# Splitting each 8192-byte weight row into two 4096-byte descriptors in a transformer-like trunk on 8 cores

## The chip, the cores and the metric

The kernel runs on all 8 NeuronCores of one Trainium2 chip, every core with its own inputs and without any exchange between cores. The metric is the device time of the slowest core in microseconds (us). The profile is of one execution, on its slowest core, core 2.

## What is computed

One layer of a hybrid trunk on x of 512 x 2048 (float32): an adaLN modulation from a vector c, a recurrent branch (RG-LRU) and a pooling branch merged by sigmoid gates, then a gated MLP of width 5632 with a causal convolution, and a final norm. Cut to what matters here, which is where the weights are used:

```python
mod = silu(c) @ ada_w + ada_b                  # ada_w: 2048 x 12288
z = h @ w_in + b_in                            # w_in: 2048 x 9216
ya = rg_lru(causal_dwconv(x_rnn)) * gelu(g_rnn)
merged = gate_a * (ya @ proj_a) + gate_b * (yb @ proj_b)
x = x + gt1 * (merged @ w_out)
up = causal_dwconv(h2 @ w_up)                  # w_up: 2048 x 11264
x = x + gt2 * ((silu(u_act) * u_lin) @ w_down) # w_down: 5632 x 2048
```

All of it is in float32, and there is one sequence of 512 tokens. Each weight is used once, by few tokens.

## The kernel before

Each core makes 64 of the 512 tokens and reads **all** the weights of the layer for it: 368.41 MB per core over its hardware queue (section 3 of the page). The weights are laid out on the host in **units** of 128 partitions x 2048 float32 (`UNIT` = 2048): one contiguous megabyte of HBM, in which each partition's row is 8192 bytes. `stream()` lists the units in the order in which they are used: the adaLN matrix (`ada`, 96 units), between them the recurrent branch's input weights (`x`, 16 units) and gate weights (`g`, tensor `w_lru`, 8 units of only 1024 elements or 4096 bytes per row), then `gr`, `xp`, `gb`, `ga`, `pb`, `pa`, `wo` and, for the MLP, `ua`, `ul` and `dn` (44 units each; the very last `dn` unit is loaded as two halves, with rows of 4096 bytes).

SyncE (SP) issues every load, in the order of `stream()`, from `load(key)` at L498 to L503. A unit goes to one of up to 11 slots of the tile `raw`; before it is issued, SP waits (`sp.wait_ge(*used(before))`) until the unit that held the slot has been used. The 16 DMA engines of the core work the queue off in order. One `dma_start` is cut by the hardware into one descriptor per contiguous row, so that a unit is 128 descriptors of 8192 bytes, 8 on each of the 16 engines, and each engine adds a 4-byte write to the semaphore `raw_in` at its end.

Behind a load stand, for most units: ScalarE rounds the unit to float32r (`w_hi`, L840), VectorE makes the rest of it (`w_lo`, L1138), and TensorE multiplies in three passes (L568 to L570 and L574 to L576). When TensorE has done so, `unit_done` goes up, and SP may load into the slot again. The `ada` units are used by TensorE and VectorE straight from `raw` (L593, L1152), and the `dn` units by TensorE (L717).

Four other megabyte loads with rows of 8192 bytes are those of x (`xT<-x_t`, L509), issued by a line of their own.

Of the kernel before, what the change touches and what calls it, by code (L numbers as in the profile page):

```python
# [46 lines left out]
HALF = AC // P  # L47


SLOTS = 13  # L50
LATE_HI = 9
G_SLOT = LATE_HI + 1
# [99 lines left out]
def slots():  # L152
# [6 lines left out]
    heads_from = units.index(("ada", EARLY, 0))  # L159
    raw, hi, loads, last = {}, {}, [0] * SLOTS, {}  # L160
    turns = {"ada": 0, "x": 0, "late": 0, "hi": 0}
# [43 lines left out]
def build(nc):  # L205
    def dram(name, shape, kind="ExternalInput"):
        return nc.dram_tensor(name, shape, F32, kind=kind).ap()
# [7 lines left out]
    w_of = {  # L215
        "ada": dram("ada_w", [len(BLOCKS), AQ, P, UNIT]),
        "x": dram("w_x", [HEADS, 2, P, UNIT]),
        "g": dram("w_lru", [HEADS, 1, P, UNIT // 2]),
        "gr": dram("w_gr", [NQ, 4, P, UNIT]),
        "xp": dram("w_xp", [NQ // 2, 4, P, UNIT]),  # L220
        "pw": dram("w_pool", [1, 1, P, UNIT]),
        "ga": dram("w_ga", [NQ, 4, P, UNIT]),
        "gb": dram("w_gb", [NQ, 4, P, UNIT]),
# [23 lines left out]
    with ctx:  # L247
# [7 lines left out]
        def at(name, shape, dt, offset):  # L255
            size = 4 * int(np.prod(shape[1:]))
            top[0] = max(top[0], offset + size)
            return nc.alloc_sbuf_tensor_at(name, shape, dt, offset=base + offset), offset + -(-size // 32) * 32


        raw, _ = at("raw", [P, LATE_HI + 2, UNIT], F32, 0)
        w_lo, _ = at("w_lo", [P, LATE_HI + 2, UNIT], F32R, 0)
        w_hi, o = at("w_hi", [P, SLOTS - LATE_HI, UNIT], F32R, 4 * UNIT * LATE_HI)

# [161 lines left out]
        def used(key):  # L426

            name, a, b = key
            if name == "ada":
                return (pe_summed, pe_units.index((a, b)) + 1) if on_pe(a, b) else (mac, macs_before(a, b + 1))  # L430
            return unit_done, w_at[key] + 1

        def loaded(key, j=0):

            return (last_half_in, 16) if j else (raw_in[raw_at[key][0]], 16 * raw_at[key][1])
# [11 lines left out]
        def halves(key):  # L447

            n, parts = w_of[key[0]].shape[3], 2 if key == w_keys[-1] else 1
            return [slice(j * n // parts, (j + 1) * n // parts) for j in range(parts)]  # L450
# [45 lines left out]
        @block.sync  # L496
        def _(sp):
            def load(key):  # L498
                slot, _, before = raw_at[key]
                if before:  # L500
                    sp.wait_ge(*used(before))
                for j, half in enumerate(halves(key)):
                    sp.dma_start(raw[:, slot, half], w_of[key[0]][key[1], key[2], :, half]).then_inc(loaded(key, j)[0], 16)  # L503

            sp.dma_start(par[:], params).then_inc(params_in, 16)
            for q in range(NQ):
                qs = slice(q * QT, (q + 1) * QT)
                load(units[q])
                sp.dma_start(xT[:, qs], x_t[q]).then_inc(x_in[q], 16)  # L509
            sp.dma_start(const[:], consts).then_inc(consts_in, 16)  # L510
            for key in units[NQ:]:
                load(key)
                if key == ("gr", 2, 0):

                    sp.wait_ge(unit_done, w_at[("x", HEADS - 1, 1)] + 1)
                if key in (("gr", 3, 0), ("gr", 3, 2), ("gb", 0, 1), ("gb", 0, 3)):
                    n = (("gr", 3, 0), ("gr", 3, 2), ("gb", 0, 1), ("gb", 0, 3)).index(key)
                    sp.dma_start(gate_b_in[:, 4 * n:4 * n + 4], gate_bias[:, 4 * n:4 * n + 4]).then_inc(bias_in[n], 16)
                if key == ("gb", 0, 0):

                    sp.wait_ge(rec_kept, HEADS)
                    sp.dma_start(par_ffn[:], params_ffn).then_inc(ffn_in, 16)
                if key == ("gb", 1, 0):

                    sp.wait_ge(pooled_lo_made, len(WINDOWS))
                    sp.dma_start(x_own[:], x_own_t).then_inc(x_own_in, 16)
            for n in range(0, NQ, 2):
                sp.wait_ge(out_made, n + 1)
                sp.dma_start(out_t[:, n * QT:(n + 1) * QT], out_sb[:, n * QT:(n + 1) * QT]).then_inc(out_done, 16)
            sp.wait_ge(out_done, 16 * NQ)  # L530
# [1084 lines left out]
```

## Time and profile before

| what | value |
|---|---|
| runs | 1121.34, 1139.36, 1117.04 us; median 1121.34 |
| span of the profiled execution (core 2, the slowest) | 1127.6 us |
| spans of its 8 cores | 1121.6 to 1127.6 us |
| TensorE matmul busy | 979.2 us, 87% |
| VectorE busy | 809.7 us, 72% |
| ScalarE busy | 597.9 us, 53% |
| q1 (all loads of SP and the stores) | 52940 packets, 368.41 MB, 97.1% of 16 engines' span |

The profiled execution has no time listed apart from its span, which is 6.3 us above the median of the runs. In the slices of the page, a digit is a tenth of busy time in 1/40 of the span. "Packets" of the DMA are its descriptors: a unit gives 128 of 8192 bytes and 16 small ones for the semaphore. The share of a queue is the sum of its packets' durations over 16 engines times the stretch, so a share and a number of packets give a mean duration.

### The profile page before, as it was taken

How to read it: one execution, taken by the hardware profiler on the slowest of the kernel's cores; microseconds unless marked ns; L12 is line 12 of the kernel's file. 1: busy time of each engine (PE TensorE's matmuls, PEld its weight loads, DVE VectorE, ACT ScalarE, POOL GpSimd, SP SyncE). 2: the span in 40 equal slices, each digit the busy share in tenths (PEclk: the TensorE clock that was granted, in tenths of full speed). 3: DMA queues.
4: the chain of work that ended last, by engine and by line, in shares of the span. 5: the costliest groups of instructions: out<-in, count | busy, mean ns of one | idle time of the engine just before them, and what ended most of it. 6: DMA issues, size and time to landing. Idle time of an engine off the chain costs nothing.

```text
span 1127.6 us, 11058 instructions; the slowest of 8 cores (1121.6 to 1127.6 us)
## 1 busy us (share of the span) xinstructions
PE 979.2 (87%) x4312; PEld 571.0 (51%) x4312; DVE 809.7 (72%) x848; ACT 597.9 (53%) x542; POOL 3.8 (0%) x15
## 2 busy tenths in 40 slices
PE   4649689999999677999999989999898889888987
PEld 1106367777777344565555545554354335444553
DVE  2456388898898858987888877796667566656673
ACT  2132345656556658866666666674445433544452
POOL 0000000000000000000000000000000000000000
PEclk9758699999999898989999999999998889888989
DMA  9999999999999979999999999999999999999994
GB/s 287 334 337 336 334 336 284 338 333 339 336 333 330 333 259 331 331 331 334 339 340 337 337 339 336 339 338 331 337 347 333 336 343 338 336 339 342 330 336 174
DMA packets 53280, 369.38 MB, mean 328 GB/s; under 512 B 5836, under 2 KB 7788, under 8 KB 9196
## 3 DMA queue, kind: packets, MB, share of 16 engines
q1 hardware_dynamic: 52940, 368.41, 97.1%
q8 instruction: 34, 0.56, 0.2%
q10 hardware_dynamic: 288, 0.26, 0.1%
q14 instruction: 18, 0.15, 0.0%
HBM read 368.12 MB, written 0.52 MB: 327 GB/s over the span
## 4 chain that ended last, share of the span: by engine, by line
DMA 26%; PE 21%; DVE 8%; ACT 5%; issue 2%; DVEq 0%; ACTq 0%
DMA raw<-w_ua 15%; PE ps L568 7%; PE ps L570 6%; PE ps L569 6%; DVE w_lo L1138 6%; ACT w_hi L840 4%; DMA raw<-w_gb 4%; DMA raw<-w_wo 2%; DMA raw<-w_ga 2%; DMA raw<-w_pa 2%; DMA raw<-w_dn 2%; PE ps L717 1%; PE ps L733 0%; ACT L960 0%; PE ps L736 0%
## 5 line engine op out<-in xcount | busy, mean ns | idle before, releaser
L1138 DVE TENSOR_TENSOR w_lo<-raw,w_hi 128x2048 fp32r<-128x2048 f32 (+1 forms) x209 | 467.9, 2248 | 133.8 <-ACT w_hi L840 133.2
L840 ACT ACTIVATE w_hi<-raw 128x2048 fp32r<-128x2048 f32 (+1 forms) x209 | 391.7, 1881 | 254.9 <-DMA raw<-w_ua 92.7
L569 PE MATMUL ps<-w_hi,h_hi 128*67 128x512 f32 (+2 forms) x704 | 286.6, 407 | 0.0
L570 PE MATMUL ps<-w_lo,h_hi 128*67 128x512 f32 (+2 forms) x704 | 286.5, 407 | 0.0
L568 PE MATMUL ps<-w_hi,h_hi 128*67 128x512 f32 (+1 forms) x480 | 199.1, 415 | 52.9 <-DVE w_lo L1138 52.5
L1152 DVE SCALAR_TENSOR_TENSOR acc<-raw,cact,acc 128x1024 f32<-128x1024 f32 x92 | 118.0, 1283 | 63.8 <-DMA raw<-ada_w 62.1
L570 PEld LDWEIGHTS ps<-w_lo,h_hi 128*67 128x67 f32 (+2 forms) x704 | 100.8, 143 | 70.4 <-issue 9.2
L569 PEld LDWEIGHTS ps<-w_hi,h_hi 128*67 128x67 f32 (+2 forms) x704 | 101.4, 144 | 61.7 <-issue 7.3
L568 PEld LDWEIGHTS ps<-w_hi,h_hi 128*67 128x67 f32 (+1 forms) x480 | 68.8, 143 | 115.6 <-DVE w_lo L1138 72.9
L568 PE MATMUL ps<-w_hi,h_lo 128*66 128x512 f32 (+1 forms) x224 | 92.6, 413 | 24.0 <-DVE w_lo L1138 24.0
L574 PE MATMUL ps<-h_hi,w_lo 128*128 128x512 f32 x256 | 104.4, 408 | 7.9 <-DVE h_lo L1131 4.8
L575 PE MATMUL ps<-h_hi,w_hi 128*128 128x512 f32 x256 | 101.4, 396 | 0.0
L576 PE MATMUL ps<-h_lo,w_hi 128*128 128x512 f32 x256 | 101.3, 396 | 0.0
L593 PE MATMUL ps<-raw,cact 128*32 128x512 f32 x352 | 54.7, 708 | 31.6 <-DMA raw<-ada_w 27.4
L717 PE MATMUL ps<-raw,uf 128*64 128x512 f32 x352 | 80.8, 599 | 0.7 <-DMA raw<-w_dn 0.7
L574 PEld LDWEIGHTS ps<-h_hi,w_lo 128*128 128x128 f32 x256 | 49.1, 192 | 32.7 <-issue 12.6
L568 PEld LDWEIGHTS ps<-w_hi,h_lo 128*66 128x66 f32 (+1 forms) x224 | 32.1, 143 | 52.3 <-DVE w_lo L1138 30.7
L576 PEld LDWEIGHTS ps<-h_lo,w_hi 128*128 128x128 f32 x256 | 49.0, 192 | 10.8
L575 PEld LDWEIGHTS ps<-h_hi,w_hi 128*128 128x128 f32 x256 | 49.2, 192 | 9.6
L846 ACT ACTIVATE sums<-ps 128x512 f32<-128x512 f32 x12 | 7.1, 593 | 84.5 <-PE ps L601 84.5
L717 PEld LDWEIGHTS ps<-raw,uf 128*64 128x64 f32 x352 | 23.1, 136 | 44.0 <-issue 39.9
L593 PEld LDWEIGHTS ps<-raw,cact 128*32 128x32 f32 x352 | 8.0, 116 | 57.4 <-DMA raw<-ada_w 39.5
(166 smaller groups left out, 775.9 us busy)
## 6 DMA issues: line engine op xcount, KB each, us to landing
raw<-ada_w SPq DMA_DIRECT2D x96, 1024.0 KB, 19.6
raw<-w_ua SPq DMA_DIRECT2D x44, 1024.0 KB, 19.7
raw<-w_ul SPq DMA_DIRECT2D x44, 1024.0 KB, 21.2
raw<-w_dn SPq DMA_DIRECT2D x43, 1024.0 KB, 18.8
raw<-w_x SPq DMA_DIRECT2D x16, 1024.0 KB, 18.2
raw<-w_gr SPq DMA_DIRECT2D x16, 1024.0 KB, 13.5
raw<-w_gb SPq DMA_DIRECT2D x16, 1024.0 KB, 19.8
raw<-w_ga SPq DMA_DIRECT2D x16, 1024.0 KB, 20.1
```

The costliest lines, as they stand in the source:

```text
L568: pe.matmul(out, a_lo, b_hi, start=start, stop=False)
L569: pe.matmul(out, a_hi, b_hi, start=False, stop=False)
L570: return pe.matmul(out, a_hi, b_lo, start=False, stop=stop)
L574: pe.matmul(out, w_l, b_hi, start=start, stop=False)
L575: pe.matmul(out, w_h, b_hi, start=False, stop=False)
L576: return pe.matmul(out, w_h, b_lo, start=False, stop=stop)
L593: mm = pe.matmul(ps[j * TILE:(j + 1) * TILE, ada_bank(i)], small["cact"][:, t:t + 1].broadcast_to([P, TILE]), w[:, j * MC:(j + 1) * MC], s ...
L717: mm = pe.matmul(ps[half, DOWN_BANK + n], uf[:, g % 2, t], down_weights(key, t), start=g == 0 and t < 2, stop=g == GROUPS - 1 and t >= QT - 2)
L840: act.activation(hi, full, ACT.Copy).then_inc(hi_made, 1)
L846: act.activation(sums[:], ps[:, ada_bank(i)], ACT.Copy).then_inc(sums_kept, 1)
L1138: v.tensor_tensor(lo, full, hi.bitcast(F32), ALU.subtract).then_inc(lo_made, 1)
L1152: v.scalar_tensor_tensor(s, w, c, s, ALU.mult, ALU.add).then_inc(mac, 1)
```

## The change

The load of a unit is issued with a largest last dimension of 4096 bytes:

```diff
+ROW_BYTES = 4096
 SLOTS = 13
...
                 for j, half in enumerate(halves(key)):
-                    sp.dma_start(raw[:, slot, half], w_of[key[0]][key[1], key[2], :, half]).then_inc(loaded(key, j)[0], 16)
+                    sp.dma_start(raw[:, slot, half], w_of[key[0]][key[1], key[2], :, half], max_dma_last_dim=ROW_BYTES
+                                 ).then_inc(loaded(key, j)[0], 16)
```

A row of 8192 bytes becomes two descriptors, the first for its lower and the second for its upper 4096 bytes; the units, slots, semaphores, waits and their order stay as they are. It touches the 340 loads of whole units. The 8 loads of `w_lru` and the 2 halves of the last `dn` unit have rows of 4096 bytes already, and the loads of x and of the parameters go by other lines. No engine's instructions move; TensorE's, VectorE's, ScalarE's and GpSimd's are the same ones in the same order.

On SP, before, around the first load of `w_lru` (first head period; the shape is that of the destination, partitions x elements):

```order
L503 DMA raw<-w_x 128x2048
L503 DMA raw<-ada_w 128x2048 x2
L503 DMA raw<-w_lru 128x1024
L503 DMA raw<-ada_w 128x2048 x2
L503 DMA raw<-w_x 128x2048
```

and the same place now:

```order
L504 DMA raw<-w_x 128x2x1024
L504 DMA raw<-ada_w 128x2x1024 x2
L504 DMA raw<-w_lru 128x1024
L504 DMA raw<-ada_w 128x2x1024 x2
L504 DMA raw<-w_x 128x2x1024
```

Nothing moved: the whole units have got a dimension of two pieces of 1024 elements within the row, and `w_lru` has not.

## Rows read from the trace of the kernel before

**Rows 1.** Span and mean granted TensorE clock, by core.

```profile
core 0: 1123.7 us, clock 0.942
core 1: 1127.3 us, clock 0.929
core 2: 1127.6 us, clock 0.932
```

**Rows 2.** The page: 40 slices in GB/s, all packets by size, and SP's queue.

```profile
GB/s 287 334 337 336 334 336 284 338 333 339 336 333 330 333 259 331 331 331 334 339 340 337 337 339 336 339 338 331 337 347 333 336 343 338 336 339 342 330 336 174
DMA packets 53280, 369.38 MB, mean 328 GB/s; under 512 B 5836, under 2 KB 7788, under 8 KB 9196
...
q1 hardware_dynamic: 52940, 368.41, 97.1%
```

**Rows 3.** Core 2 by stretch of us: busy time of each engine, clock, DMA share, GB/s.

```profile
160.00:180.00 20.00, 18.21 (x81) 12.47 (x80) 18.94 (x20) 10.41 (x14) 0.00 (x0) 0.91 0.87 279
180.00:400.00 220.00, 208.06 (x983) 149.26 (x985) 189.93 (x182) 130.31 (x148) 0.00 (x0) 0.98 1.00 334
400.00:420.00 20.00, 16.61 (x77) 8.32 (x77) 10.31 (x7) 12.20 (x14) 0.00 (x0) 0.91 0.68 224
700.00:1100.00 400.00, 353.24 (x1522) 187.24 (x1520) 272.27 (x328) 197.66 (x135) 0.00 (x0) 0.94 1.00 338
```

**Rows 4.** The chain of work that ended last, by line.

```profile
DMA raw<-w_ua 15%; PE ps L568 7%; PE ps L570 6%; PE ps L569 6%; DVE w_lo L1138 6%; ACT w_hi L840 4%; DMA raw<-w_gb 4%; DMA raw<-w_wo 2%; DMA raw<-w_ga 2%; DMA raw<-w_pa 2%; DMA raw<-w_dn 2%; PE ps L717 1%; PE ps L733 0%; ACT L960 0%; PE ps L736 0%
```

**Rows 5.** SP's waits: total us, times, longest.

```profile
SPq L503 <- PE ps L570: 558.2, 181, 12.2
```

**Rows 6.** SP's issues of raw: ns min/median/max, first and last start.

```profile
L503 SPq DMA_DIRECT2D raw<-ada_w x96: 327/444/3731, 1.2 to 374.7; - x96
...
L503 SPq DMA_DIRECT2D raw<-w_ua x44: 327/328/328, 689.7 to 1060.3; - x44
```

**Rows 7.** The page, issues: KB each, median us from issue to landing.

```profile
raw<-w_ua SPq DMA_DIRECT2D x44, 1024.0 KB, 19.7
```

**Rows 8.** SP in order of time: one issue of gate_bias (start us, us).

```profile
456.70 0.66 SPq L518 DMA_DIRECT2D lo_f<-gate_bias  x1
```

**Rows 9.** The last loads of core 0, same columns as Rows 3.

```profile
1106.00:1110.00 4.00, 3.36 (x18) 1.65 (x20) 0.35 (x2) 0.76 (x2) 0.00 (x0) 1.00 0.66 225
```

**Rows 10.** The last loads of core 1, same columns as Rows 3.

```profile
1110.00:1112.00 2.00, 1.68 (x8) 0.48 (x8) 0.00 (x0) 0.48 (x1) 0.00 (x0) 1.00 0.76 315
```

**Rows 11.** DMA of core 2, 1108 to 1110.6 us: packets, MB, share.

```profile
DMA packets 171, 0.84 MB, mean 323 GB/s; under 512 B 20, under 2 KB 20, under 8 KB 117
...
q1 hardware_dynamic: 171, 0.84, 77.6%
```

**Rows 12.** The same, 1110.6 to 1113.5 us.

```profile
DMA packets 117, 0.45 MB, mean 157 GB/s; under 512 B 17, under 2 KB 17, under 8 KB 108
...
q1 hardware_dynamic: 116, 0.44, 36.8%
```

**Rows 13.** The same, 700 to 1100 us.

```profile
DMA packets 18527, 135.03 MB, mean 338 GB/s; under 512 B 2057, under 2 KB 2057, under 8 KB 2057
...
q1 hardware_dynamic: 18509, 134.78, 99.6%
```

**Rows 14.** The same around w_lru loads: 136.5 to 141.5 us.

```profile
DMA packets 277, 1.62 MB, mean 324 GB/s; under 512 B 31, under 2 KB 31, under 8 KB 129
...
q1 hardware_dynamic: 275, 1.60, 96.4%
```

**Rows 15.** The same, 207 to 211 us.

```profile
DMA packets 235, 1.34 MB, mean 334 GB/s; under 512 B 22, under 2 KB 22, under 8 KB 122
...
q1 hardware_dynamic: 235, 1.34, 99.3%
```

**Rows 16.** The same, 305.4 to 310.4 us.

```profile
DMA packets 302, 1.69 MB, mean 338 GB/s; under 512 B 36, under 2 KB 36, under 8 KB 155
...
q1 hardware_dynamic: 302, 1.69, 100.4%
```

## The prediction

> **What bounds the kernel now.** I read the engines' shares first. None of the compute engines is full: TensorE's matmuls are at 87% of the span, VectorE at 72%, ScalarE at 53%. SP's queue, which carries all weights, holds the 16 DMA engines for 97.1% of the span [rows 2]. The slices are flat at 330 to 347 GB/s from the second to the 39th, but for two [rows 2]. The reader should see in the stretches that the DMA share is 1.00 both where TensorE is nearly full (208 of 220 us) and where it is not (353 of 400 us), with the same rate, 334 and 338 GB/s [rows 3]. The two low slices are places where the queue ran dry because slots came free late: share 0.87 at 160 to 180 us and 0.68 at 400 to 420 us, together 2.6 + 6.4 = 9 us without reading [rows 3]. The chain of waits agrees: its largest piece is the landing of a load, `w_ua` 15%, and the compute pieces between are 4 to 7% each [rows 4]. The chain cannot tell how long a load would have taken with an idle queue, so I go by the share. SP waits 558 us in total at L503 for TensorE to free a slot [rows 5], but it does so with a deep queue behind it: a `w_ua` load lands 19.7 us after its issue [rows 7], and at 338 GB/s a megabyte takes 3.1 us, so about 6 loads stand in the queue. The time is therefore the bytes over the rate at which the 16 engines read, plus about 9 us of dry queue and some 14 us of work behind the last load. The clocks of the cores are alike [rows 1].
>
> **How long a row takes.** From 700 to 1100 us the queue holds only units: 18509 - 2057 = 16452 rows of 8192 bytes and 2057 semaphore writes in 0.996 x 16 x 400 = 6374 us of engine time [rows 13]. With the small ones counted at nothing that is 0.387 us per row. That is the price **under load**.
>
> The price **without load** shows at the end. By their spans core 0 ends 3.6 us before core 1 [rows 1]. While core 0 reads its last units, it moves 225 GB/s with 0.66 of its engines' time, which is 341 per full share, the same as in the middle [rows 9]; core 1, the later one, gets 315/0.76 = 414 per full share in its last loads [rows 10]. Core 2 does likewise. Its last two stretches give two equations. With 117 - 20 = 97 rows of 4096 bytes (a) and 171 - 117 = 54 of 8192 (b): 97a + 54b = 0.776 x 16 x 2.6 = 32.3 us [rows 11]. With 91 and 8: 91a + 8b = 0.368 x 16 x 2.9 = 17.1 us [rows 12]. They give b = 0.309 us and a = 0.160 us (0.159 if a semaphore write takes 10 ns). So an engine alone needs 309 ns for 8192 bytes and 2 x 160 = 320 or 2 x 159 = 318 ns for the same bytes in two pieces: **each further descriptor costs 8 to 12 ns** of its engine. And of the 387 ns under load, 78 are waiting for data, which goes away when the other readers stop. I read this as a limit that is shared outside the core: the memory behind two cores, of which each now takes about 338 GB/s. TensorE and its neighbours still work at the end, so it isn't they that made the DMA wait.
>
> The Trainium skill (HBM Reference, Specifications) says that a pair of cores shares one memory of about 716 GB/s, some 358 per core when both stream. Two cores here take 2 x 338 = 676, so the row lies 6% below that figure. That is the same reading of who sets the rate, and it changes no term.
>
> **The change part by part.**
> *More descriptors on the engines.* 340 units x 128 rows = 43520 more descriptors, 2720 on each engine. At 8 to 12 ns they hold each engine for 22 to 33 us more if nothing hides them. What hides them is the 78 ns of waiting per row: an engine that could deliver 8192 bytes in 318 ns is still well below 387. If the shared memory gives the two cores 676 GB/s whatever their engines ask for (32 engines at 318 ns would ask for 2 x 412 GB/s), the extra 8 to 12 ns come off the wait and the row stays at 387 ns. Cost: 0 under load. Where the other core is not reading, the cover is gone: its dry 9 us and the 4 us or so at the end, 13 of 1110 us, so 13/1110 x 27 us = 0.3 us. I take +1 us with the start.
> *Does the cover hold?* The only 4096-byte rows under load are those of `w_lru`, eight loads. In three stretches around them: 98 + 100 + 119 = 317 rows of 4096 and 146 + 113 + 147 = 406 of 8192 in 77.1 + 63.6 + 80.3 = 221.0 us of engine time [rows 14 to 16]. With b = 0.387 that leaves a = 0.201 (all seven such stretches of this core give 0.202, and the single ones 0.189 to 0.22). With b = 0.3895, the mean over the whole queue (0.971 x 16 x 1127.6 us over 368.41 MB [rows 2]), a = 0.198. So two pieces take 396 to 402 ns where one row takes 387 to 390: 7 to 15 ns more, or 2720 x that = **19 to 41 us** if it held for all of them. It is as much as the bare cost, which speaks against cover. But it also is what a shared limit would show while only one engine in some is slowed: the slowed one loses a little of its turn, and the others take it. When all 32 are slowed alike nobody takes it, and the limit stays. So I take 0 and keep 41 us as the upper end.
> *Below nothing.* Two shorter requests could also mix better at the memory, and nothing in the trace excludes that. The best slice has 347 GB/s against 338 [rows 2], 2.6%: of the 1095 us of engine time that is 28 us. That is the lower end.
> The Trainium skill (DMA: Bandwidth & Descriptors, iDMA fabric) has a load stream with 1 MiB per DMA and 4 KiB rows, which is the form after the change: 408.7 GB/s with the core alone and about 702 for two. The first agrees with 2 x 159 ns (412). By the second a core would get 351 instead of 338 GB/s, and the sum would be 40 us less, 1081 us. The same page (Why small descriptors are slow) counts about 3 cycles per packet, and the rows show 8 to 12 ns; by 3 cycles of 850 MHz the uncovered cost would be 10 us.
> *SP's issues.* An issue takes 328 ns with the queue at rest and 444 ns in the median of `ada_w` [rows 6]. The nearest row for 256 pieces is `gate_bias`, 66 partitions x 4 pieces = 264, with 660 ns [rows 8]. 340 x 0.33 = 112 us more of SP's time stand against 558 us in which it waits for slots, and each is 0.3 us later with 19.7 us of queue ahead of it: 0. At the start, issues take up to 3731 ns [rows 6] when about ten loads are in flight, so the queue has a bottom. If that is counted in descriptors, it now holds about five loads, SP stands in its issue rather than in its wait, and 5 x 3.1 = 15 us of queue are still enough. What is queued behind SP's instruction is only its next loads.
> *Landings.* A unit's halves still raise the semaphore once, when all is in. Nothing starts earlier.
>
> Sum: 1127.6 + 1 = 1128.6 us of span; less the 6.3 us by which this execution lies above the median: **1122 us**. About 2% (22 us) is what a measurement of this kernel can tell from no change.
>
> **The rivals.**
> *Slower: the cover is not there.* An engine's waiting is a matter of latency, met at random by each row, and not of a shared total; then the cost of the descriptor adds to it. For: the `w_lru` stretches, and that most bytes move at the bare speed in between. Against: the rate of core 1 jumps by a fifth when core 0 ends [rows 9, 10]. Price 8 to 15 ns x 2720 = 22 to 41 us: 1143 to 1163, most likely 1147. It decides when the added time per row is more than what the wait gives back, 8 ns being the point where it passes 2%. Chance 0.24.
> *Faster: shorter requests share the memory better.* The two pieces of a row are asked for one after the other, and the other core's requests can come in between; the memory would lose less in turning from one core to the other. For: 338 GB/s is not the most that a slice shows. Against: the addresses and their order are the same. At 347 GB/s everywhere it is the 28 us of above; TensorE is near its own limit from 180 to 400 us (208 of 220 us [rows 3]), and if that stretch gains nothing it is 0.026 x 875 = 23 us: 1094 to 1099, and with the 4.3 us by which the fastest run lies below the median down to 1090. Chance 0.20.
> The Trainium skill's stream of 4 KiB rows (same page and section as above) is this rival with a larger effect: the 1081 us given there.
> *The change doesn't do what it says:* the pieces are joined again by the queue. Then the packet count stays at 52940 and the time at 1121. Chance 0.02.
>
> **How the numbers follow.** Forecast 0.54, within 1115 to 1132. With 0.02 it is "same"; of the slower case a sixth (0.04) ends below 2%, and of the faster one a little (0.01). So faster 0.19, same 0.61, slower 0.20. The range takes in the likely part of both rivals: from 1090 to 1150 leaves out what could go further on either side, about 0.06 below (another price of the same rival) and a third of the slower case (0.08) above.
>
> **What the profile would show.** q1 with 52940 + 43520 = 96460 packets. If the forecast holds: GB/s per slice still 330 to 345 with share 1.00, about 35000 packets from 700 to 1100 us and 0.194 us per piece, and `w_ua` landing near 19 us (or 15, if the queue is counted in descriptors). If the slower rival holds: 328 to 330 GB/s at share 1.00, and 0.198 us. If the faster one does: 345 GB/s and above, the last loads before 1090 us, and TensorE's waits for `w_lo` between 700 and 1100 us shorter. In each case the last stretches show 0.159 us per piece for the later core. I would be wrong in the mechanism if the share fell well under 1.00: then the issue or the queue's depth, which I count at nothing, is the bound.

## The result, and the profile after

The changed kernel takes 1143.66 us in the median (1141.15 to 1159.14, 4 runs) against 1120.44 us for the kernel before: ratio 1.0202, 95% interval [1.0166, 1.0238]. A second measurement on another occasion, below as `split_all`, gave 1138.11 against 1116.28 us, ratio 1.0177 [1.0151, 1.0203]. The change makes the kernel slower by 20 to 23 us. (Executions slowed by a disturbance are in no ratio: one of 1159 us here, and the profiled one of `rows_2048` below, which took over twice the time, so that no rows of it are shown.)

The page of the changed kernel (core 4, the slowest, where it was core 2 before), with the rows that answer to [rows 2] and [rows 7]:

```profile
span 1139.3 us, 11058 instructions; the slowest of 8 cores (1130.4 to 1139.3 us)
...
GB/s 287 335 328 331 329 333 328 328 335 327 333 329 326 337 256 344 316 339 333 328 329 337 322 336 333 331 335 326 338 330 325 339 321 340 331 329 337 323 340 163
DMA packets 96800, 369.38 MB, mean 324 GB/s; under 512 B 5836, under 2 KB 7788, under 8 KB 96236
...
q1 hardware_dynamic: 96460, 368.41, 97.7%
...
raw<-w_ua SPq DMA_DIRECT2D x44, 1024.0 KB, 20.1
```

q1 has 96460 packets, just 52940 + 43520, so the rows were split and not joined again. The queue still holds the engines for 97.7% of the span, the bytes are the same, and the landing time is about what it was. What changed is the rate: slices of 316 to 344 GB/s where there were 330 to 347. The stretches of the same core, with the columns of [rows 3]:

```profile
160.00:180.00 20.00, 18.21 (x91) 12.73 (x89) 17.74 (x17) 11.95 (x15) 0.00 (x0) 1.00 0.98 321
...
700.00:1100.00 400.00, 359.73 (x1489) 188.11 (x1488) 267.35 (x322) 194.48 (x133) 0.00 (x0) 0.88 1.00 332
```

The DMA share is 1.00 again and the rate 332 instead of 338 GB/s, 1.8% less. VectorE and ScalarE are a little less busy there than before (267 and 194 us for 272 and 198), since less arrived. TensorE's granted clock is lower in this stretch, 0.88 for 0.94, but that isn't what costs the time: in `split_all` it is 0.94 again with a rate of 334, and that run is slower by 20 us all the same. The queue of the same core from 700 to 1100 us, to be put beside [rows 13]:

```profile
DMA packets 34407, 132.81 MB, mean 332 GB/s; under 512 B 2025, under 2 KB 2025, under 8 KB 34390
...
q1 hardware_dynamic: 34390, 132.58, 99.6%
```

34390 - 2025 = 32365 pieces took 0.996 x 16 x 400 = 6374 us, or 0.197 us each. Two of them take **394 ns where the row of 8192 bytes took 387**. Of the cost of a further descriptor, 8 to 12 ns, 7 arrive in the time, so nearly all of it. On SP, the issues became longer and the waits shorter:

```profile
L504 SPq DMA_DIRECT2D raw<-ada_w x96: 367/866/6966, 1.2 to 376.2; - x96
...
L504 SPq DMA_DIRECT2D raw<-w_ua x44: 367/494/2293, 693.0 to 1069.3; - x44
```

```profile
SPq L504 <- PE ps L572: 436.2, 176, 9.7
```

The shortest issue grew only from 327 to 367 ns. The long ones (median of `w_ua` 494, longest 2293, where before all were at 328 [rows 6]) are, as I read them, SP standing in front of a full queue; it waits less for slots, 436 instead of 558 us [rows 5]. With a DMA share of 1.00 this cost nothing.

The price of a piece without load came out as foreseen. Core 2 is the later one of its pair here (1136.8 us against 1130.4 for core 3), and in its last loads it shows

```profile
1118.00:1122.00 4.00, 3.44 (x17) 0.92 (x13) 0.00 (x0) 0.71 (x2) 0.00 (x0) 1.00 0.77 313
```

which is 16 x 4096 x 0.77 / 313 = 161 ns per 4096 bytes; the prediction said 159.

### The profile page after: what moved, and what is told of

Read it like the earlier page. It is cut to its first block, busy times and chain, and to the rows that moved or that the text cites. A ratio compares the mean times of both kernels' runs of the same rounds, so it can differ in the third digit from the quotient of the medians.

```text
span 1139.3 us, 11058 instructions; the slowest of 8 cores (1130.4 to 1139.3 us)
## 1 busy us (share of the span) xinstructions
PE 990.7 (87%) x4312; PEld 574.2 (50%) x4312; DVE 809.9 (71%) x848; ACT 597.7 (52%) x542; POOL 3.8 (0%) x15
## 3 DMA queue, kind: packets, MB, share of 16 engines
q1 hardware_dynamic: 96460, 368.41, 97.7%
## 4 chain that ended last, share of the span: by engine, by line
DMA 29%; PE 19%; DVE 9%; ACT 5%; issue 1%; DVEq 0%; ACTq 0%
DMA raw<-w_ua 16%; DVE w_lo L1140 7%; PE ps L570 6%; PE ps L571 6%; PE ps L572 6%; ACT w_hi L842 4%; DMA raw<-w_pa 4%; DMA raw<-w_gb 3%; DMA raw<-w_ga 2%; DMA raw<-w_wo 2%; DMA raw<-w_dn 2%; PE ps L719 0%; PE ps L735 0%; DVE lo_f L1328 0%; ACT L962 0%
## 5 line engine op out<-in xcount | busy, mean ns | idle before, releaser
L571 PE MATMUL ps<-w_hi,h_hi 128*67 128x512 f32 (+2 forms) x704 | 289.9, 412 | 0.0
L572 PE MATMUL ps<-w_lo,h_hi 128*67 128x512 f32 (+2 forms) x704 | 289.6, 411 | 0.0
L570 PE MATMUL ps<-w_hi,h_hi 128*67 128x512 f32 (+1 forms) x480 | 201.5, 420 | 45.9 <-DVE w_lo L1140 45.7
L719 PE MATMUL ps<-raw,uf 128*64 128x512 f32 x352 | 87.5, 638 | 2.6 <-DMA raw<-w_dn 2.5
L1290 DVE TENSOR_TENSOR shift_b<-tap_sum,ps 128x4 f32<-128x4 f32 x22 | 3.4, 155 | 52.8 <-PE ps L738 52.8
```

The source lines that it names most:

```text
L570: pe.matmul(out, a_lo, b_hi, start=start, stop=False)
L571: pe.matmul(out, a_hi, b_hi, start=False, stop=False)
L572: return pe.matmul(out, a_hi, b_lo, start=False, stop=stop)
L719: mm = pe.matmul(ps[half, DOWN_BANK + n], uf[:, g % 2, t], down_weights(key, t), start=g == 0 and t < 2, stop=g == GROUPS - 1 and t >= QT - 2)
```

## The experiments

Four theories were set against each other. **A**: each further descriptor holds its engine for 8.2 ns (the lower end of the 8 to 12 ns of the last loads) and the waiting for data stays what it is. **B**: the memory behind two cores sets a fixed rate, so that descriptors are free while an engine alone is faster; this is what the forecast rested on. **C**: shorter requests make the memory less efficient. **D**: the cost is SP's longer issue and the shorter queue. "An engine alone" means 301 + n x 8.2 ns for 8192 bytes in n pieces, an estimate from the two durations of the last loads; it gives 309, 317, 334, 367, 432 and 563 ns for 1, 2, 4, 8, 16 and 32 pieces.

### Again, and in smaller pieces: split_all, rows_2048, rows_1024

```diff
-ROW_BYTES = 4096
+ROW_BYTES = 2048      # rows_2048;  1024 in rows_1024;  split_all is the changed kernel
```

> The changed kernel once more, for a second measurement beside the other runs. Theory A (each further descriptor costs its engine 8.2 ns and the waiting stays): 2720 x 8.2 = 22 us, ratio 1.020.

> The changed kernel with four pieces of 2048 bytes per row instead of two of 4096. Theory A (each further descriptor holds its engine for about 8 ns and the waiting for data stays as it is): three further descriptors on 2720 rows per engine, 3 x 8.2 x 2720 = 67 us, ratio to the kernel before about 1.060. Theory B (the memory behind two cores sets the rate, descriptors are free as long as an engine alone is faster): an engine alone needs 301 + 4 x 8.2 = 334 ns per row, under the 387 of now, so about the time of the kernel before or of the changed one, ratio 1.00 to 1.02. Theory C (shorter requests make the memory itself less efficient): more than A, ratio 1.08 or above, with a waiting time per row that grows.

> The changed kernel with eight pieces of 1024 bytes per row. Theory A: seven further descriptors, 7 x 8.2 x 2720 = 156 us, ratio about 1.14. Theory B: an engine alone needs 301 + 8 x 8.2 = 367 ns, still under 387, ratio 1.00 to 1.03. Theory C: ratio above 1.18.

| pieces per row | theory A | measured | us measured | us over before |
|---|---|---|---|---|
| 2 | 1.020 | 1.0202 [1.0166, 1.0238] and 1.0177 [1.0151, 1.0203] | 1143.66 and 1138.11 | 23 and 22 |
| 4 | 1.060 | 1.0608 [1.0562, 1.0655] | 1184.53 | 66 |
| 8 | 1.14 | 1.1346 [1.1324, 1.1369] | 1269.35 | 151 |

For 1, 3 and 7 further descriptors on 2720 rows per engine, A says 22, 67 and 156 us; measured were 22 to 23, 66 and 151. B falls: it allows 2 or 3% at most. C falls too, at least as a large term, since the cost per descriptor does not grow. In `rows_1024`, the stretch from 700 to 1100 us:

```profile
700.00:1100.00 400.00, 326.29 (x1365) 169.56 (x1364) 251.40 (x272) 189.92 (x131) 0.00 (x0) 0.94 1.01 296
```

The engines are full, and move 296 GB/s. At 16 x 8192 bytes x 1.01 / 296 that is about 447 ns per 8192 bytes, of which an engine alone would need 367: a wait of 80 ns. It was 78 in the kernel before, although the pair now takes only 592 GB/s from the memory instead of 676.

That an engine alone needs 367 ns can be seen in the same trace. Core 1 ends first, and from 1242 to 1246 us core 0 and core 1 show

```profile
1242.00:1246.00 4.00, 2.53 (x13) 0.79 (x11) 0.00 (x0) 0.73 (x2) 0.00 (x0) 1.00 1.09 355
1242.00:1246.00 4.00, 4.00 (x28) 2.54 (x28) 1.63 (x8) 1.28 (x3) 0.61 (x1) 1.00 0.01 5
```

355 GB/s on one core is 16 x 8192 / 355 = 369 ns per 8192 bytes. Here the rate is the measure and not the share: at 1.09 the durations of the packets add up to more than the time of 16 engines, so they overlap.

### A part of the loads: split_ffn

```diff
-                    sp.dma_start(..., max_dma_last_dim=ROW_BYTES
+                    sp.dma_start(..., max_dma_last_dim=ROW_BYTES if key[0] in ("ua", "ul", "dn") else 8192
```

> Only the 131 whole units of ua, ul and dn are split, the other 209 keep rows of 8192 bytes. Theory A: 131 x 8 x 8.2 ns = 8.6 us, ratio 1.008. Theory D (what costs is SP's longer issue and the shorter queue, which would show where slots are late, at 160 to 180 and 400 to 420 us): ratio 1.000, since this part has no late slots. If the shared memory turned slower only beyond some share of short requests, it would be 0 or the whole 22 us.

Measured: 1125.41 us, ratio 1.0074 [1.005, 1.0097], beside 1.0177 of `split_all` on the same chip at the same time. 131 of 340 units give 8.3 us of the 19.8. D falls (its ratio of 1.000 lies outside the interval), and so does the threshold, which allowed 0 or 22 us. The two kinds of rows stand in one trace (core 1, the first stretch whole, the second split):

```profile
500.00:680.00 180.00, 168.36 (x731) 95.38 (x730) 147.36 (x92) 116.66 (x74) 0.00 (x0) 1.00 1.00 339
700.00:1100.00 400.00, 348.82 (x1499) 180.17 (x1499) 264.82 (x329) 191.28 (x130) 0.00 (x0) 0.95 1.00 333
```

At full share the rate is 339 before the split loads begin and 333 GB/s after, the same 1.8%.

### Without computation: stream_rows

```python
for name, first, row in STAGES:       # 32 units each, 8 loads in flight (16384: 4 loads of two units); then wait for all
    ...
    sp.dma_start(dst, rows, max_dma_last_dim=row).then_inc(loaded[slot], 16)
```

> Leaves out all computation: SP only loads weights, 32 MB in each of six stages with rows of 8192, 4096, 16384, 2048, 1024 and 8192 bytes, and zeros are stored as the output. Mean engine time for 8192 bytes while all cores read. Theory A: 387, 395, 383, 412, 445, 387 ns, so 339, 332, 342, 318, 295 and 339 GB/s per core. Theory B: 387 ns and 339 GB/s in all stages. If computing on the engines has a part in the waiting for data, all stages lie clearly above 339 GB/s.

Core 0, the middle of each stage (rows of 8192, 4096, 16384, 2048, 1024, 8192 bytes; columns: POOL busy, clock, DMA share, GB/s):

```profile
12.00:92.00 80.00, 0.00 (x0) 1.00 1.00 341
118.00:196.00 78.00, 0.00 (x0) 1.00 1.01 337
222.00:300.00 78.00, 0.00 (x0) 1.00 1.00 337
325.00:406.00 81.00, 0.00 (x0) 1.00 1.01 319
432.00:520.00 88.00, 0.00 (x0) 1.00 1.00 296
546.00:620.00 74.00, 0.00 (x0) 1.00 1.00 343
```

A had said 339, 332, 342, 318, 295, 339. The loads alone behave nearly as in the kernel (341 to 343 GB/s for 338, and 337 for 332), so computing on the engines and the slots have hardly a part in the waiting. One value is off: rows of **16384** bytes, with half of the descriptors saved, give 337 and not 342 GB/s on this core, and 337 to 343 on the eight. No gain over 8192 bytes is seen there. That 8192 is better isn't shown either, since the same stage of 8192 bytes gave 335 in a later run (`stream_load`).

### Other forms of the same pieces: stream_forms and two_loads

```python
small:   raw[:, slot, j * AC:(j + 1) * AC] <- 128 rows of 4096 bytes, one behind the other   # two loads per MB
halves:  raw[:, slot, j * AC:(j + 1) * AC] <- rows[:, j * AC:(j + 1) * AC]                    # lower, then upper halves
eight:   raw[0:96:12, 4 * slot:4 * slot + 4] <- 8 rows of 32768 bytes, 3 loads in flight
```

> Leaves out all computation: only loads. Stages of 32 MB: rows of 8192; rows of 4096 that lie one behind the other (the form of w_lru); lower halves, then upper halves of the rows; the split rows of the change; then 21 MB each over 8 partitions 12 apart, so on 8 of the 16 engines, with pieces of 8192 and of 4096; then rows of 8192 again. Theory A, engine time per 8192 bytes: 382, 390, 390, 390, then the bare 309 and 318 plus a much smaller wait that is the same for both, and 381. If the w_lru form waits more by itself (as the stretches of the kernel before suggested), its stage lies above 395. If the waiting comes from how many engines read the shared memory, the 8-engine stages wait 30 ns or less per 8192 bytes.

Core 0: whole, small, halves, split, and whole again at the end:

```profile
12.00:92.00 80.00, 0.00 (x0) 1.00 1.00 343
118.00:198.00 80.00, 0.00 (x0) 1.00 1.00 338
222.00:300.00 78.00, 0.00 (x0) 1.00 1.00 331
328.00:410.00 82.00, 0.00 (x0) 1.00 1.00 334
...
730.00:805.00 75.00, 0.00 (x0) 1.00 0.99 342
```

The form of `w_lru` (338 GB/s) waits no more than the split rows (334), and taking the halves apart (331) changes the rate by 1% at most. The shape of the addresses is not what costs. The 8-engine stages of this run told nothing: with three small loads in flight the queue ran empty between them (share 0.45 where 0.50 is full); `stream_load` below repeats them with eleven.

```diff
-                    sp.dma_start(raw[:, slot, half], ...).then_inc(loaded(key, j)[0], 16)
+                    for piece in pieces:          # the lower, then the upper halves of all 128 rows
+                        sp.dma_start(raw[:, slot, piece], ...).then_inc(loaded(key, j)[0], 16)
```

> Every load of a whole unit is issued as two, first the lower 4096 bytes of all 128 rows and then the upper ones: as many pieces as in the changed kernel, but the two pieces of a row no longer follow each other, and one further semaphore write of about 9 ns per engine and unit. Theory A: 22 us + 340 x 9 ns = 3 us, ratio 1.023. Theory E (the memory loses when a row is asked for in two requests that follow each other): clearly below 1.02. If it is the nearness of the two pieces that keeps the cost small: clearly above 1.03.

Measured: 1156.29 us, ratio 1.0349 [1.0321, 1.0376], 15 us more than A allows. The stretches of core 3:

```profile
20.00:160.00 140.00, 99.96 (x396) 52.16 (x395) 65.71 (x74) 41.40 (x59) 0.10 (x1) 0.70 0.99 326
160.00:180.00 20.00, 18.40 (x72) 12.75 (x70) 17.39 (x17) 7.38 (x7) 0.00 (x0) 0.76 0.85 291
180.00:420.00 240.00, 222.81 (x1033) 158.24 (x1032) 197.49 (x191) 134.94 (x155) 0.00 (x0) 0.95 0.97 314
420.00:450.00 30.00, 18.51 (x76) 9.96 (x75) 15.88 (x12) 21.86 (x21) 0.00 (x0) 0.83 0.72 226
450.00:700.00 250.00, 228.49 (x981) 133.95 (x980) 203.70 (x152) 163.89 (x131) 0.00 (x0) 0.97 1.00 327
700.00:1100.00 400.00, 353.09 (x1526) 187.05 (x1526) 271.87 (x321) 201.23 (x141) 0.00 (x0) 0.95 1.01 333
```

From 700 us on, the rate is the 332 to 334 GB/s of the split rows. Most of the rest lies before 450 us, where the queue ran dry: 1.4 + 3.0 + 7.2 + 8.4 = 20 us without reading, where the kernel before had 9. So 11 of the 15 us are dry queue and not a price per piece. I had not counted on it for this run. The others lie in a lower rate at full share: 327 GB/s from 450 to 700 us, where `split_all` has 334 from 500 to 700; 2% of 250 us are 5 us. Why that stretch is slower and the last one isn't, no run shows. A sign of its cause is in the landings:

```profile
raw<-w_ua SPq DMA_DIRECT2D x88, 512.0 KB, 15.0
```

15.0 us at 333 GB/s (1.57 us per half megabyte) are 9.5 loads in flight, 5 MB, where the kernel before had 6 of a megabyte each. The issues of `w_ua` took 1060 ns in the median, where before they took 328 [rows 6]. That the queue takes some ten loads and no more would explain both; it was not tested by itself.

### How the wait answers to the load: stream_engines and stream_load

```python
sp.dma_start(raw[0:parts, slot], w[first + u, 0:parts])        # stream_engines: 128, 120, 104, 121, 119, 128
```

> Leaves out all computation: only loads with rows of 8192 bytes, 32 in each of six stages, over 128, 120, 104, 121, 119 and 128 partitions. If a load is spread over the largest number of engines up to 16 that divides its partitions, these are 16, 15, 13, 11, 7 and 16 engines. Theory B (a fixed total of the memory, 338 GB/s per core): mean time per row 387 with 16, 363 with 15, 315 with 13 and the bare 309 ns with 11 and 7. Theory A in its pure form (a wait met at random by each row, whatever the load): 387 ns in all stages. In between: the wait shrinks with the load but is still over 20 ns with 13 engines.

Core 2, fifth and sixth stage (119 partitions, then 128):

```profile
552.00:700.00 148.00, 0.00 (x0) 1.00 0.44 179
733.00:805.00 72.00, 0.00 (x0) 1.00 0.99 340
```

The share of 0.44 confirms 7 engines for 119 partitions. They need 16 x 8192 x 0.44 / 179 = 322 ns per row, a wait of 13. Stages two to four failed as a measurement: with 120, 104 and 121 partitions core 0 had 219, 188 and 168 GB/s at shares of 0.95, 0.82 and 0.70. The shares are those of 15, 13 and 11 engines, but a row took 546 to 572 ns, longer than with 128 partitions, and what held it up is not known.

The sixth stage was not meant as a measurement, and says the most. Core 1 began it some 25 us before its neighbour core 0 was through with the fifth. Core 1 with 16 engines, then core 0 with 7:

```profile
741.00:765.00 24.00, 0.00 (x0) 1.00 1.02 425
741.00:765.00 24.00, 0.00 (x0) 1.00 0.44 177
```

Core 1 needs 16 x 8192 x 1.02 / 425 = 315 ns per row, a wait of 6, while the pair reads 602 GB/s. In `rows_1024` the pair read 592, no more, and each core waited about 80. So it is not the bytes of the pair that make a core wait. (The times are those of each core's own trace; how the two clocks lie to each other is not known, but the rate of 425 itself shows the stretch.)

> Leaves out all computation: only loads. Stages with rows of 8192, pieces of 1024, of 512 and of 256 bytes over 128 partitions (16 engines), then 8 partitions 12 apart (8 engines) with pieces of 8192 and of 4096 and eleven loads in flight instead of three, then rows of 8192. The question is what becomes of the wait of 73 ns per 8192 bytes when the engines ask for less. Theory A with a fixed wait: 382, 441, then 16 x 27 + 73 = 505 ns for 512 bytes (260 GB/s) and 32 x 17.6 + 73 = 636 ns for 256 bytes (206 GB/s). Theory B' (the wait is what is missing to a limit of the pair, and goes when the engines alone are slower than that): 441, then the bare 432 and 563 ns. With 8 engines per core, thus 16 per pair: if the wait depends on how many engines read, it is 30 ns or less per 8192 bytes, and 8 to 9 ns apart between the two sizes; if it does not, 382 and 390 ns again.

The stages are those of `stream_rows` with other sizes, and "eight" with `2 * slot:2 * slot + 2` and eleven loads in flight. Core 0: 8192, 1024, 512, 256 bytes on 16 engines, 8192 and 4096 on 8 engines, 8192 on 16.

```profile
12.00:92.00 80.00, 0.00 (x0) 1.00 1.00 335
118.00:210.00 92.00, 0.00 (x0) 1.00 1.00 286
236.00:350.00 114.00, 0.00 (x0) 1.00 0.95 242
374.00:440.00 66.00, 0.00 (x0) 1.00 0.98 190
464.00:562.00 98.00, 0.00 (x0) 1.00 0.49 183
588.00:690.00 102.00, 0.00 (x0) 1.00 0.50 181
713.00:788.00 75.00, 0.00 (x0) 1.00 1.00 342
```

B' had said 432 ns for 512 bytes, so 303 GB/s, and 563 ns or 233 GB/s for 256 bytes. The cores got 242 and 190, while the pair took 484 and 380: what is missing to a limit of 676 doesn't explain it. By the share, the time per 8192 bytes is 16 x 8192 x 0.95 / 242 = 515 ns and, for 256 bytes, 676, against 505 and 636 by a fixed wait. But these two stages don't measure a wait per packet cleanly. The 256-byte stage in 40 slices, and core 1 near the end of its own, when core 0 read little (share 0.32 from 450 to 455 us):

```profile
DMA  9999993995997399589999999959938995993998
450.00:458.00 8.00, 0.00 (x0) 1.00 1.36 228
```

In some slices the engines were idle for most of the time, and at a share of 1.36 the packets overlap. Only the rates can be compared: 228 GB/s beside a neighbour that reads little, 190 beside one that reads. The neighbour costs time here too; how much of it is a wait in each packet stays open.

The two 8-engine stages, packet by packet (464 to 562 us, then 588 to 690 us):

```profile
DMA packets 3282, 17.93 MB, mean 183 GB/s; under 512 B 1094, under 2 KB 1094, under 8 KB 1094
...
q1 hardware_dynamic: 3281, 17.92, 49.4%
```

```profile
DMA packets 5621, 18.43 MB, mean 181 GB/s; under 512 B 1124, under 2 KB 1124, under 8 KB 5620
...
q1 hardware_dynamic: 5620, 18.42, 49.8%
```

(3281 - 1094) pieces in 0.494 x 16 x 98 = 775 us are 354 ns each; (5620 - 1124) in 813 us are 181 ns each, 362 for two. Less some 4 ns for the semaphore writes (an estimate, at 9 ns each), that is a wait of about 40 ns in both, half of that with 16 engines, and again 8 ns between the sizes. I had said 30 ns or less, so the direction is as expected and the size was underrated. The loads of these stages are also small (128 KB) and go to 8 partitions, so the number of engines is not the only thing that differs.

## Why the forecast held in its range and missed in its mechanism

- **What bounds the kernel**: right. The rate of the queue sets the time; 1.8% of rate became 1.8 to 2.0% of time.
- **The price of a descriptor** on an engine alone, 8 to 12 ns, or 22 to 33 us in all: right, at its lower end. 8.2 ns reproduces the runs with 2, 4 and 8 pieces within about 5 us.
- **The cover, the step that failed.** The prediction took the 78 ns of waiting per row as what is missing to a shared total, which would shrink as the descriptor's time grows, and so counted the 22 us at nothing ("Cost: 0 under load"). The runs show a wait that stays near 73 to 82 ns per 8192 bytes between 1 and 8 pieces, while the pair goes from 686 down to 592 GB/s. It follows how many engines of the neighbour read: 6 to 13 ns beside 7 of them, about 40 with 8 on each core (in another form of load), near 0 for the last core of a pair. A time that is added to each row hides nothing. Why the wait follows the engines, and not in proportion, is open.
- **The rival "the cover is not there"** is what happened: the cost adds to the wait, at its price (22 to 41 us; measured 20 to 23). That each row meets its wait at random, as a matter of latency, is not shown by any run. I gave it 0.24. The forecast of 1122 us was 22 us short, and the time lies in the range only because part of that rival was in it; that was no merit of the mechanism.
- **The stretches around w_lru** pointed there with 7 to 15 ns per row, and I set them aside by saying that a single slowed engine loses its turn. `stream_forms` shows that the form has no penalty of its own, so they were a fair sample; 7 ns was the better end.
- **The jump in rate when core 0 ends** [rows 9, 10] was seen rightly and read too far. It shows that the neighbour makes a core wait. It does not show that the sum of the two is fixed.
- **SP's issues and the queue's depth at nothing**: right for this change (share 1.00, `split_ffn`). Not for `two_loads`, where the queue ran dry for 11 us more. The issue itself was overrated: 367 ns where `gate_bias` had suggested 660.
- **Faster, by better sharing**: no sign of it in any size from 256 to 16384 bytes.

The Trainium skill (DMA: Bandwidth & Descriptors, iDMA fabric) has about 702 GB/s for two cores that stream rows of 4 KiB. In this form the streams here gave 334 to 337 GB/s on a core with its neighbour reading, about 672 for two. The measurement decides: the 1081 us that followed from that figure are 57 to 63 us below the two medians.

## What to carry to other kernels

When a kernel is bound by its loads and the DMA share is 1.00, a waiting time inside the packets is no cover: multiply the number of further descriptors per engine by the difference between two small packets and one large one, and expect to see all of it. To tell a fixed shared rate from a wait that adds, ask for less and see whether the wait shrinks; a neighbour that has finished doesn't tell them apart, and one that reads with fewer engines does. Keep contiguous rows as long as the layout has them up to 8192 bytes, and let each issue carry a lot: `two_loads` lost 15 us more with twice the issues, most of it to a queue that ran dry.

## What the runs showed of the hardware that I had not expected

- Rows of 16384 bytes moved 337 to 343 GB/s per core and rows of 8192 bytes 335 to 343, with both cores of a pair reading.
- The wait did not shrink with the rate: some 80 ns per 8192 bytes at 296 GB/s per core, in pieces of 1024 bytes, and 73 to 82 at 335 to 343.
- Beside a neighbour with 7 engines, a core read 425 GB/s (602 for the pair); with 16 engines on each core, pieces of 1024 bytes gave 296 (592 for the pair).
- The durations of small packets overlap: 16 engines showed a share of 1.09 with pieces of 1024 bytes and 1.36 with 256.
- Spreading 120, 104 or 121 partitions made rows of 8192 bytes slower (219 GB/s at a share of 0.95) than 128 (343 at 1.00).
- The queue held about 6 loads of a megabyte (slots set that), but only 9.5 of half a megabyte.

The Trainium skill (DMA: Bandwidth & Descriptors, Why small descriptors are slow) puts the fixed part of a packet at about 3 cycles; at its 850 MHz that is, as an estimate, 3.5 ns. The 7.9 to 8.5 ns seen here per further descriptor (151, 66 and 22 to 23 us over 7, 3 and 1 times 2720) are more than twice that, at every size from 4096 down to 1024 bytes.
